# Seven-product units of a matrix product: sums gathered in three PSUM banks, and five of six units that way in two phases

**Profiler page.** How to read it: one execution, slowest core, us unless ns; L and a number is a source line. 1 busy time by engine, 2 the same in 40 slices (tenths; PEclk the granted TensorE clock), 3 DMA queues, 4 the chain that set the end, 5 groups by cost and what they waited for, 6 DMA issues and landing times.

```text
span 2332.9 us, 32885 instructions
## 1 busy us (share of the span) xinstructions
PE 2312.4 (99%) x14414; PEld 2077.3 (89%) x14414; DVE 1457.3 (62%) x1560; ACT 921.5 (40%) x1043; POOL 318.0 (14%) x219
## 2 busy tenths in 40 slices
PE   9999999999999999999999999999999999999998
PEld 8999889897899998898988999888888988999887
DVE  6887436564588873366656877735545656877724
ACT  5444235455544442242432444422322442444421
POOL 1332000230023310001000233000000000233000
PEclk9999999999999999999999999999999999999999
DMA  4333323212133332242521232322322522233331
GB/s 168 109 109 109 109 73 136 73 55 73 55 109 109 109 118 90 91 149 72 199 73 73 91 104 96 126 90 95 133 98 81 191 72 73 91 109 109 109 104 59
DMA packets 34719, 238.66 MB, mean 102 GB/s; under 512 B 4108, under 2 KB 4492, under 8 KB 6800
## 3 DMA queue, kind: packets, MB, share of 16 engines
q1 hardware_dynamic: 34432, 236.56, 29.3%
q10 hardware_dynamic: 144, 0.00, 0.0%
HBM read 234.46 MB, written 2.10 MB: 101 GB/s over the span
## 4 chain that ended last, share of the span: by engine, by line
PE 94%; DVE 3%; ACT 2%; issue 1%; POOL 0%; DMA 0%; DVEq 0%; ACTq 0%
PE bank L673 29%; PE bank L551 26%; PE bank L573 23%; PE bank L1022 4%; PE bank L638 4%; PE bank L661 1%; PE bank L876 1%; PE bank L1050 1%; PE bank L1071 1%; DVE w_lo L1715 1%; ACT w_hi L1196 0%; PE bank L808 0%; PE bank L818 0%; DVE gate_s L1873 0%; PE bank L716 0%
## 5 line engine op out<-in xcount | busy, mean ns | idle before, releaser
L1715 DVE TENSOR_TENSOR w_lo<-raw,w_hi 128x2048 fp32r<-128x2048 f32 x207 | 480.1, 2321 | 398.8 <-ACT w_hi L1196 342.6
L1196 ACT ACTIVATE w_hi<-raw 128x2048 fp32r<-128x2048 f32 x207 | 394.3, 1912 | 534.1 <-DMA raw<-w_full 340.5
L551 PE MATMUL bank<-a_hi,w_hi 128*128 128x512 f32 (+1 forms) x1152 | 411.8, 357 | 1.9 <-DVE w_lo L1715 1.5
L551 PE MATMUL bank<-a_lo,w_hi 128*128 128x512 f32 (+1 forms) x1152 | 408.1, 354 | 0.0
L551 PE MATMUL bank<-a_hi,w_lo 128*128 128x512 f32 (+1 forms) x1152 | 408.1, 354 | 0.0
L673 PE MATMUL bank<-w_hi,h_hi 128*128 128x512 f32 x692 | 269.8, 390 | 0.0
L673 PE MATMUL bank<-w_hi,h_lo 128*128 128x512 f32 x692 | 269.3, 389 | 0.0
L673 PE MATMUL bank<-w_lo,h_hi 128*128 128x512 f32 x692 | 269.2, 389 | 0.0
L551 PEld LDWEIGHTS bank<-a_hi,w_hi 128*128 128x128 f32 x1152 | 218.2, 189 | 33.8 <-DVE w_lo L1715 1.9
L551 PEld LDWEIGHTS bank<-a_lo,w_hi 128*128 128x128 f32 x1152 | 218.0, 189 | 30.6
L551 PEld LDWEIGHTS bank<-a_hi,w_lo 128*128 128x128 f32 x1152 | 218.1, 189 | 29.0 <-issue 0.2
(11 more groups left out here) (358 smaller groups left out, 4984.7 us busy)
## 6 DMA issues: line engine op xcount, KB each, us to landing
raw<-w_full SPq DMA_DIRECT2D x207, 1024.0 KB, 4.8
rows_ab<-rows SPq DMA_DIRECT2D x8, 1024.0 KB, 6.8
x<-x SPq DMA_DIRECT2D x4, 512.0 KB, 4.2
mem_raw<-mem SPq DMA_DIRECT2D x2, 1024.0 KB, 8.0
out<-x SPq DMA_DIRECT2D x3, 512.0 KB, 2.6
raw<-w_full SPq DMA_DIRECT2D x2, 512.0 KB, 6.0
ab_rows<-ab_rows SPq DMA_DIRECT2D x1, 768.0 KB, 7.4
wg_raw<-w_gates SPq DMA_DIRECT2D x1, 512.0 KB, 5.9
```

The source lines that it names most:

```text
L551: last = mm(bank[:, b + m, cols], w[:, s, c0:c0 + P], act_in[:, k, cols], start=(k == 0 and j == 0), stop=(k == KD - 1 and j == 2))
L1196: S.activation(w_hi[:, u % SLOTS, :], raw[:, u % SLOTS, :], ACT.Copy).then_inc(w_hi_done, 1)
L1715: V.tensor_tensor(w_lo[:, u % SLOTS, :], raw[:, u % SLOTS, :], w_hi[:, u % SLOTS, :], ALU.subtract).then_inc(w_split, 1)
```

**Timings so far.**

| what | value |
|---|---|
| median of three runs | 2331.91 us |
| the profiled execution | 2334.64 us, its span 2332.9 us |
| granted clock of TensorE, mean | 0.997 |
| PE busy | 2312.4 us, 99% |
| DVE busy | 1457.3 us, 62% |
| ACT busy | 921.5 us, 40% |
| POOL busy | 318.0 us, 14% |

**Computes.**

```python
def swiglu_ffn(x, w_in, w_out):                 # networks 0 and 1
    gate, up = jnp.split(x @ w_in, 2, axis=-1)
    return (jax.nn.silu(gate) * up) @ w_out     # 2816 hidden features
...                                             # networks 2 and 3: the gate goes through a causal
                                                # convolution over 3 tokens and gelu, then times up
```

**Patch.** It does four things.

1. Of the units 3 to 20, five in six are seven units in `up2` and `up3` (units 8, 14 and 20 are plain), 15 per phase in place of 12. `up0` and `up1` keep theirs.
2. The seven products go to three banks. Two of them are added by TensorE onto a product that already stands in the bank, one after the other (`start` is not set), and ScalarE copies the partial sum out in between: `copy_a11b11`, `copy_s1t1` and `copy_u`, 128x256 each. Three additions by VectorE are left (`c11`, `c12`, `c22`). The last of the seven products (`fourth_product`) waits for the third addition, `c22`; inside a run it is issued in the third place of the next unit, at the end of a run at once. The product with the up half is split in two halves.
3. One of GpSimd's three sums moves to VectorE (`third_weight_sum`).
4. The first tap of a seven unit and the taps' sum stand in the fourth bank, and the order inside step n changes: on ScalarE the gate's first operation stands ahead of `w_hi` of unit n+2; on VectorE the first two `low_tokens` of a phase stand ahead of the taps.

```diff
-TWO_OF_THREE = [u for u in range(SEVEN0, SEVEN1) if (u - SEVEN0) % 3 < 2]
-SEVENS = [range(SEVEN0, SEVEN1), range(SEVEN0, SEVEN1), TWO_OF_THREE, TWO_OF_THREE]
+FIVE_OF_SIX = [u for u in range(SEVEN0, SEVEN1) if (u - SEVEN0) % 6 < 5]
+SEVENS = [range(SEVEN0, SEVEN1), range(SEVEN0, SEVEN1), FIVE_OF_SIX, FIVE_OF_SIX]
...
+        def first_of_run(f, u):
+            return not is_seven(f, u - 1)
+        def last_of_run(f, u):
+            return not is_seven(f, u + 1)
...
             def rest_weight_sums(f, u):
...
                 G.tensor_tensor(s2, w[:, 2 * QS:3 * QS], w[:, 0:QS], ALU.subtract).then_inc(second_sum, 1)
                 gp.wait_ge(second_sum, j + 1)
-                G.tensor_tensor(s3, w[:, 3 * QS:4 * QS], s2, ALU.subtract)
                 G.tensor_tensor(s4, w[:, QS:2 * QS], s2, ALU.subtract).then_inc(rest_sums, 1)
...
+            def fourth_product(f, u):
+                s, b = (U0[f"up{f}"] + u) % SLOTS, up_bank(f, u)
+                pe.wait_ge(t_split, 4 * f + 4)
+                pe.wait_ge(*c22_at(f, u))
+                product(b, (w_hi[:, s, :], w_lo[:, s, :]), 3 * QS, t_block(4), False).then_inc(gemm_done, 1)
...
+                product(b, w, 0, b_block(0, 0), True).then_inc(product_done, 1)
                 pe.wait_ge(t_split, 4 * f + 2)
+                product(b + 1, w, 2 * QS, t_block(1), True).then_inc(product_done, 1)
+                if run_starts:
+                    product(b + 2, w, QS, b_block(1, 0), True).then_inc(product_done, 1)
+                else:
+                    fourth_product(f, u - 1)
                 pe.wait_ge(s_split, j + 1)
+                pe.wait_ge(t_split, 4 * f + 3)
+                pe.wait_ge(*copied_at(f, u, "A11 B11"))
+                product(b, s23, 0, t_block(2), False).then_inc(product_done, 1)
+                pe.wait_ge(*copied_at(f, u, "S1 T1"))
+                product(b + 1, s4, 0, b_block(1, 1), False).then_inc(product_done, 1)
+                if not run_starts and not run_ends:
+                    product(b + 2, w, QS, b_block(1, 0), True).then_inc(product_done, 1)
+                pe.wait_ge(*copied_at(f, u, "U"))
+                product(b, s23, QS, t_block(3), False).then_inc(gemm_done, 1)
+                if run_ends:
+                    if not run_starts:
+                        product(b + 2, w, QS, b_block(1, 0), True).then_inc(product_done, 1)
+                    fourth_product(f, u)
...
             def up(f):                                          # ScalarE, step n
...
+                        S.activation(dst, src, ACT.Silu).then_inc(gate_done, 1)
+                    if is_seven(f, n + 2):
+                        split_upto(U0[name] + n + 2)
+                    if is_seven(f, n + 1):
+                        copy_a11b11(f, n + 1)
+                    if conv:
+                        act.wait_ge(conv_done, 2 * (F0[f] - F0[2] + n) + 2)
+                        S.activation(dst, taps, ACT.Gelu_apprx_tanh).then_inc(gate_done, 1)
+                    if is_seven(f, n + 1):
+                        copy_s1t1(f, n + 1)
                     if is_seven(f, n + 2):
                         high_sums(f, n + 2)
...
+                    if is_seven(f, n + 1):
+                        copy_u(f, n + 1)
                     if n + 2 >= SEVEN0:
                         split_upto(U0[name] + n + 2 + (n >= SEVEN1 - 1))
...
+            def third_weight_sum(f, u):                         # VectorE
+                dve.wait_ge(second_sum, j + 1)
+                V.tensor_tensor(s23_raw[:, j % 2, QS:2 * QS], w[:, 3 * QS:4 * QS], s23_raw[:, j % 2, 0:QS],
+                                ALU.subtract).then_inc(third_sum, 1)
...
+            def c22(f, u):
+                late, b = h32[:, u, 256:512], up_bank(f, u)
+                dve.wait_ge(*copied_at(f, u, "S1 T1"))
+                dve.wait_ge(gemm_done, gemm_at(f"up{f}", u, 0))
+                V.tensor_tensor(late, late, bank[:, b, 0:256], ALU.add).then_inc(results, 1)
...
                     if is_seven(f, n):                          # VectorE, step n
-                        seven_results(f, n)
+                        c12(f, n)
+                        if last_of_run(f, n):
+                            c22(f, n)
+                            c11(f, n)
+                        else:
+                            c11(f, n)
+                            c22(f, n)
...
+                    if is_seven(f, n + 2):
+                        third_weight_sum(f, n + 2)
                         split_upto(U0[name] + n + 2)
```

More of the change, by code:

```diff
@@ L104, in build @@
         h32 = arena("h32", [P, KF, T], f32, 0)
-        gate_c = arena("gate_c", [P, T], f32, 44)
-        gate_s = arena("gate_s", [P, 2, T], f32, 46)
+        gate_t = [arena(f"gate_t{n}", [P, T], f32, kb) for n, kb in enumerate((44, 48))]
+        gate_f = arena("gate_f", [P, T], f32, 46)
         QT = KD // 2 * (T // 2)
@@ L269, in build @@
         second_sum = sem("second_sum")
[L270 to L271 removed]
+        third_sum = sem("third_sum")
+        product_done = sem("product_done")
+        copied = sem("copied")
         dve_link = sem("dve_link")
@@ L560, in feature_units, with product, b_block, t_block @@
                         feature_tile(name, u, m, slice(0, T)).then_inc(gemm_done, 1)
+            def product(b, weights, c0, moving, first):
+                (w, low), (m_high, m_low) = weights, moving
+                for k in range(KD // 2):
+                    for i, (st, mv) in enumerate(((w, m_high), (low, m_high), (w, m_low))):
+                        done = mm(bank[:, b, 0:256], st[:, c0 + k * P:c0 + k * P + P], mv[:, k, :],
+                                  start=(first and k == 0 and i == 0), stop=(k == KD // 2 - 1 and i == 2), skip_group_check=True)
+                return done
+            def b_block(k, n):
+                return block_b(a_hi, k, n), block_b(a_lo, k, n)
+            def t_block(n):
+                return t_hi[:, n - 1, :, :], t_lo[:, n - 1, :, :]
+            def fourth_product(f, u):
[3 more added lines that the diff above has]
+                product(b, (w_hi[:, s, :], w_lo[:, s, :]), 3 * QS, t_block(4), False).then_inc(gemm_done, 1)
             def seven_unit(f, u):
@@ L564, in seven_unit @@
                 j, s, b = NTH_SEVEN[f, u], (U0[name] + u) % SLOTS, up_bank(f, u)
-                w, acts = (w_hi[:, s, :], w_lo[:, s, :]), (a_hi, a_lo)
+                w = w_hi[:, s, :], w_lo[:, s, :]
                 s23 = s23_hi[:, j % 2, :], s23_lo[:, j % 2, :]
                 s4 = s4_hi[:, j % 2, :], s4_lo[:, j % 2, :]
[L569 to L581, removed]
+                run_starts, run_ends = first_of_run(f, u), last_of_run(f, u)
                 pe.wait_ge(w_split, U0[name] + u + 1)
@@ L1231, in high_sums, with copy_a11b11, copy_s1t1, copy_u @@
                 act.wait_ge(rest_sums, j + 1)
+                act.wait_ge(third_sum, j + 1)
                 S.activation(s23_hi[:, j % 2, :], s23_raw[:, j % 2, :], ACT.Copy)
                 S.activation(s4_hi[:, j % 2, :], s4_raw[:, j % 2, :], ACT.Copy).then_inc(s_high, 1)
-            def copy_first(f, u):
-                act.wait_ge(first_product, NTH_SEVEN[f, u] + 1)
-                S.activation(h32[:, u, 0:256], bank[:, up_bank(f, u), 0:256], ACT.Copy).then_inc(first_copied, 1)
+            def copy_a11b11(f, u):
+                act.wait_ge(*hidden_at(f, u - 2))
+                act.wait_ge(*product_at(f, u, "A11 B11"))
+                S.activation(gate_t[u % 2][:, 0:256], bank[:, up_bank(f, u), 0:256], ACT.Copy).then_inc(copied, 1)
+            def copy_s1t1(f, u):
+                act.wait_ge(*product_at(f, u, "S1 T1"))
+                S.activation(h32[:, u, 256:512], bank[:, up_bank(f, u) + 1, 0:256], ACT.Copy).then_inc(copied, 1)
+            def copy_u(f, u):
+                act.wait_ge(*product_at(f, u, "S2 T2"))
+                S.activation(gate_t[u % 2][:, 256:512], bank[:, up_bank(f, u), 0:256], ACT.Copy).then_inc(copied, 1)
             def hidden_high(f, u):
```

103 lines of the change are left out of this document (46 added, 57 removed).

**After the run.** The edit hardly moved the run time (+0.25%).

The changed kernel takes 2338.74 us (median of 12 executions, 2336.91 to 2340.95), the kernel before 2332.21 us on the same chips (median of 12). The ratio is 1.0025, with a 95% interval of 1.0017 to 1.0033: slower, by 5.8 us by the ratio and 6.5 by the medians, where +5.8 was forecast. The profiled execution takes 2338.82 us, its span is 2336.9 us.

A forecast was written before the change was run, and what follows sets the result against it. The prediction took TensorE's chain of waits (94% of the span) as the bound. Matmuls -6.8, ends of runs +10.3 and starts +2.3 gave +5.8 us on 2331.9, so 2337.7 us, with an 8-in-10 range of 2328.5 to 2344.

The forecast's parts named there:

- Matmuls, -6.8: TensorE in `up2` and `up3`: six more seven units at 1.13 us each bring -6.8 us; accumulated products keep their rate.
- VectorE inside a run, 0: VectorE's step within runs: back 0.4 us before it is needed in all four phases, so no TensorE wait, 0 us.
- the unknown that gave the bound of +6: Taps of `up2` and `up3` writing PSUM, which no row showed: if they took twice their time, up to +6 us.
- the order that was forecast, s4 first: VectorE and GpSimd inside a run: GpSimd's s4 goes first and VectorE's third sum stands behind it.
- Ends of runs, 8 x 1.29 = +10.3: Last unit of each of 8 runs: TensorE's fourth product waits 1.29 us for `c22`; +10.3 us, bounds +5.6 to +14.
- Starts, +2.3: Units 3 and 4 of each phase: waits for `copy_a11b11` behind `w_hi`; +2.1, +0.8, -0.3, -0.3, together +2.3, bounds -4.4 to +6.
- 1 to 2 us a phase that were named as a sign: Units 3 and 4 of each phase: TensorE's idle times for ScalarE's L1284 should add up to 1 to 2 us.
- The sum: Whole kernel: -6.8 + 10.3 + 2.3 = +5.8 us, a median of 2337.7 us.
- No wait at the ends: Rival at the run ends: TensorE would not wait for `c22`; faster, 2325.1 or 2327.4 us; chance 11%.
- chain of 99% TensorE: Argument for the faster rival: the profile's chain of waits shows 99% TensorE, and VectorE has less to do.
- No change: Rival: ends cost 0.7 us each and starts nothing, -1.2 us, 2330.7 us; chance 17%, 37% with the forecast's share.
- The slow clock after the new waits: Rival at the run ends: slow matmuls after each wait, 1.8 us more each, 2352 us; slower by much, 10%.

The follow-up runs named there:

- the eighth experiment: Changed kernel with both ScalarE moves and units 3 to 20 all seven units, plus one unused VectorE maximum per seven unit of `up2`, `up3`: 2334.27 us.
- The first experiment: Changed kernel with `w_hi` of the plain unit ahead of `copy_u` at the last unit of each run: 2328.98 us, ratio 0.9989 to the kernel before.
- the fifth experiment: Changed kernel with the list of before (two of three units seven units in `up2` and `up3`): 2355.62 us, ratio 1.0097 to the kernel before.
- the fourth experiment: Kernel before with the new list alone (five of six units seven units), its own four banks and five additions: 2333.15 us, ratio 1.0008.
- the sixth: Changed kernel with both ScalarE moves and units 3 to 20 all seven units, third weight sum back on GpSimd: 2324.20 us, ratio 0.9965 to the kernel before.

**Why the prediction was right.**

By its own steps:

- *Matmuls, -6.8.* 84 matmuls of a unit inside a run take 9.77 us, also where they add onto a standing product. Right. (By the kernel four of the seven products are added so: S2T2, S3T3 and the fourth in one bank, S4B22 in another. The description of the change speaks of two.)
- *VectorE inside a run, 0.* Right. `c22` waits for TensorE 0.40 us in `up2` and 0.48 in `up0` (0.4 predicted; the items listed for a step of `up2` add up to 8.4 to 8.6 us, not 8.5 to 8.7, and 0.3 + 2 x 1.30 is 2.9 and not 2.7, but the count itself goes on from 2.97). Taps that write PSUM take 1.54 for two, as those of the earlier trace rows; the unknown that gave the bound of +6 is nothing. In `up2` the third sum takes 1.28 where 0.69 is usual, and ends 0.54 behind s4 (1399.11 + 1.30 = 1400.41, 1400.95): it stands behind GpSimd's operation. The rule of the Trainium skill that the prediction weighed ("SBUF — State Buffer", Who interferes with whom: an exclusive lock, not a shared bandwidth) agrees with it, and the eighth experiment shows the same row at 0.69 when the two no longer meet. But the order that was forecast, s4 first, is only that of the inner units of `up2` and `up3`, where the taps keep VectorE until s4 is under way. In `up0` and `up1` VectorE has no taps and is there first, idle until s2 ends, and it is GpSimd's s4 that takes 1.79 in place of 1.30. One unit of `up0`:

```profile
101.92 0.69 DVE L1883 TENSOR_TENSOR s_raw<-raw,s_raw 128x512 f32<-128x512 f32 x1 [0.94 <-POOL s_raw L524]
101.97 1.79 POOL L526 TENSOR_TENSOR s_raw<-raw,s_raw 128x512 f32<-128x512 f32 x1
```

  It did not spoil the forecast, as one of the two waits for the other either way: `w_lo` starts 3.29 us behind `c22` there (100.56 to 103.85) and 3.40 in `up2` (1397.69 to 1401.09).
- *Ends of runs, 8 x 1.29 = +10.3.* Measured 1.31 four times and 1.35 four times, 10.64 in all. The first experiment takes `w_hi` from behind `copy_u`; all eight waits go, and 8 to 10 us with them. So cause and size are both shown. This term decides the sign.
- *Starts, +2.3.* The first and the last of `up0` are these:

```profile
55.60 0.35 PE L591 MATMUL bank<-t_hi,s_hi 128*128 128x256 f32 x1 [0.50 <-ACT gate_t L1284]
65.35 0.36 PE L591 MATMUL bank<-t_hi,s_hi 128*128 128x256 f32 x1 [0.81 <-ACT gate_t L1284]
```

  With a third of 0.19 extra between them they make 1.82 in `up0` (2.1 forecast); `up1` has 0.87 (0.8), `up2` and `up3` 1.94 each (1.9) against 2.18 and 2.13 before. Sum +2.3, as forecast; the single entries are off by up to 0.3, and the 0.71 us that TensorE idles for L1284 in `up1` is below the 1 to 2 us a phase that were named as a sign.
- *The sum.* -6.8 + 10.64 + 2.3 = +6.1, the phases show +7.1, the medians +6.5. Some 0.2 us a phase is in no term. Most of it is the matmul behind each wait: at all eighteen waits of these phases it starts 0.07 to 0.08 us late, 1.3 us in all, where the kernel before has four of 0.1.
- *The rivals.* "No wait at the ends" fell with the rows above. (Its "chain of 99% TensorE" is a slip: 99% is the busy share, the chain has 94%.) "No change" fell too, by less: the ends cost 1.33 and not 0.7 each, the starts 2.3 and not nothing, and 6.5 us is more than the 4.7 that counted as no change. The slow clock after the new waits didn't come (granted clock 1.00 in all four phases), nor after the 2.20 us of the fifth experiment. What the prediction didn't weigh is how the parts stand to each other: the list without the banks gains nothing, and the banks with full runs gain some 13 us as soon as two operations of ScalarE stand elsewhere.

**What to carry to other kernels.**

When an engine that never waited gets a wait in the middle of its work, follow the list of each engine behind that wait at the edges of a run (first two units, last unit), not only in the steady state: here the steady state was right in all phases and the edges cost 13 us. An operation whose input is long there (`w_hi`) must not stand behind one that waits for the bottleneck engine (`copy_u`), unless what follows it is not needed sooner. The idle time shown on an engine is no exact measure of its margin where it shares a lock: load it, and see. And where two engines share one, ask for each phase which of them comes first.

**What the runs showed of the hardware that I had not expected.**

TensorE's clock after a short wait. The same instruction of the changed kernel (L717, waits for `o`) comes twice, in two layers, after the same idle time, and is followed once by matmuls at the usual rate and once by some eight at 0.63 us. Its rows, and the windows of 5 us from each of the two:

```profile
1237.39 0.50 PE L717 MATMUL bank<-w_hi,o_hi 128*128 128x512 f32 x1 [1.83 <-DVE o L2428]
...
1933.30 0.50 PE L717 MATMUL bank<-w_hi,o_hi 128*128 128x512 f32 x1 [1.83 <-DVE o L2428]
...
1933.94 0.63 PE L717 MATMUL bank<-w_hi,o_lo 128*128 128x512 f32 x1
```

```profile
1237.39:1242.39 5.00, 5.00 (x22) 4.16 (x23) 1.68 (x2) 1.13 (x2) 1.61 (x1) 1.00 0.00 0
1933.30:1938.30 5.00, 5.00 (x15) 3.96 (x16) 1.67 (x2) 1.13 (x2) 1.60 (x1) 0.66 0.02 3
```

15 matmuls in place of 22, at a granted clock of 0.66: the lower of the two levels, 1.2 GHz, for most of the stretch, then 2.4 GHz again. In the profile of before both places were slow, the first of them in the earlier trace rows, and in the fourth experiment so was a plain unit after 1.81 us of idle time in `up2` (below) and after 1.87 in `up3`:

```profile
1363.71 0.50 PE L551 MATMUL bank<-a_hi,w_hi 128*128 128x512 f32 x1 [1.81 <-DVE w_lo L1715]
...
1366.40 0.63 PE L551 MATMUL bank<-a_hi,w_lo 128*128 128x512 f32 x1
```

After a longer wait in the fifth experiment nothing was slow, by its row and the 5 us behind it:

```profile
1339.53 0.36 PE L591 MATMUL bank<-t_hi,w_hi 128*128 128x256 f32 x1 [2.20 <-DVE h L1922]
```

```profile
1339.53:1344.53 5.00, 5.00 (x28) 4.37 (x29) 3.92 (x5) 4.63 (x5) 0.00 (x0) 1.00 0.46 147
```

Nor was it after 1.88 us in the sixth. So the length of the idle time alone doesn't decide it; what does stays open. It is worth 1.7 us each time, and two executions of kernels with the same waits may differ by that: a reason to compare single profiles phase by phase.
